# Row statistic of x from token rows, values ahead of q, and x landing beside the keys' weights in rows of 4096 B

## The diff under test

Three edits that belong together:

1. Chunk k of x's first half and chunk k of the keys' weights lie side by side in one tensor `first` and land in `FIRST`, an own place at 160 KB; chunks 1 to 7 come in one DMA of 512 KB with 4096 B per partition, chunk 0 in two of 256 KB. x's second half lands in `X_LATER` in four DMAs of 512 KB. Nothing waits for x's place any more.
2. The statistic comes from x once more, by token rows (`x_rows`, 4 MB in four DMAs of 1 MB, the last two issued once all of x is split). ScalarE squares each block of 128 tokens and accumulates the sum along the row into `SS`. The squares by chunk, GpSimd's sums, the ones products and the diagonals are gone. Both turns of the statistic come after all keys. ScalarE copies the first four key blocks out of PSUM, so that banks 0 to 3 are free.
3. The groups run V0, V1, V2, V3, Q; the turn of q follows Q at once. The splits of values 0 and 1 and of q's weights are put between the rounds of the keys.

The number of matmuls per group, and all that follows group U, stay as they were.

```diff
-TOKEN_GROUPS = ("V0", "V1", "V2", "Q", "V3", "V4", "U", "V5", "GV", "V6", "V7")
+TOKEN_GROUPS = ("V0", "V1", "V2", "V3", "Q", "V4", "U", "V5", "GV", "V6", "V7")
@@ sync
-            for k in range(KC):
-                load_x(k, 0)
-                sp.dma_start(W_RAW[k // 4][:, k % 4, :], weights[k // 4][:, tok(k % 4, HALF)])...
-            for k in range(KC):
-                load_x(k, 1)
+            sp.dma_start(FIRST[:, 0, 0, :], first[0][:, 0, :]).then_inc(x0_in, 16)
+            sp.dma_start(FIRST[:, 0, 1, :], first[0][:, 1, :]).then_inc(first_in[0], 16)
+            for k in range(1, KC):
+                sp.dma_start(FIRST[:, k, :, :], first[k]).then_inc(first_in[k], 16)
+            for i in range(KC // 2):
+                sp.dma_start(X_LATER[:, 2 * i:2 * i + 2, :], x_later[:, 2 * i:2 * i + 2, :])...
             for u in (U_V, U_V + 1):
                 load_unit(u)
+            for i in range(TB // 2):
+                if i == TB // 4:
+                    sp.wait_ge(x_lo, 2 * KC)
+                sp.dma_start(X_ROWS[:, 2 * i:2 * i + 2, :], x_rows[:, 2 * i:2 * i + 2, :])...
@@ gpsimd
-            (one squaring of chunk 0 and 14 additions of squares)
-            rstd(RS, SS, D, diag, 2)
+            rstd(RS, SS, D, x_summed, TB)
@@ scalar
             for k in range(KC):
                 x_split_hi(k, 0)
                 weight_hi(act, k // 4, k % 4)
-                if k:
-                    x_square(k, 0)
             for k in range(KC):
                 x_split_hi(k, 1)
-                x_square(k, 1)
-            weights_hi(act, U_V)
-            act.wait_ge(acc_added, 2 * KC - 1)
-            split_hi(SUM_HI[:, :], ACC[:, :]).then_inc(sum_hi, 1)
-            weights_hi(act, U_V + 1)
+            for f in range(4):
+                act.wait_ge(k_done, f + 1)
+                nc.scalar.activation(K_RAW[:, f, :], PS[:, f, :], ACT.Copy).then_inc(k_raw, 1)
+            weights_hi(act, U_V, U_V + 1)
+            for b in range(TB):
+                act.wait_ge(x_rows_in[b // 2], 16)
+                nc.scalar.activation(X_ROWS[:, b, :], X_ROWS[:, b, :], ACT.Square, accum_out=SS[:, b:b + 1])...
+            for i in range(HEADS):
+                keys_hi(i)
+                (after i = 3 values_hi(0), 4 weights_hi(U_Q), 5 weights_hi(U_Q + 1), 6 values_hi(1))
             values_hi(2)
+            values_hi(3)
             weights_hi(act, U_GVA)
             act.wait_ge(group_done, group_count("Q"))
             nc.scalar.activation(Q[:, :], PS[:, TOKEN_BANK["Q"], :], ACT.Copy, scale=R_OWN)...
-            values_hi(3)
             act.wait_ge(q_turned, 1)
@@ vector
-                dve.wait_ge(*((x_sq, i) if i else (acc_added, 1)))
-            dve.wait_ge(sum_hi, 1)
-            split_lo(SUM_LO[:, :], ACC[:, :], SUM_HI[:, :]).then_inc(sum_lo, 1)
-            diagonals(DG[:, :, :], blocks(PS[:, 6:8, :]...), TB, 0, SS)
             (the low parts in the same new order as on scalar; copy_r(1) after i = 3, not 1)
@@ tensor
-            (four ones products after keys(1, 0); the two turns before and within keys(1, 2))
             keys(1, 0) to keys(1, 3)
+            pe.wait_ge(k_raw, 4)
+            pe.wait_ge(wide_made, 1)
+            turn(lambda b: DG[:, b, :], 3, range(4), range(4)).then_inc(wide_turned, 1)
             token_group("V0", 0, U_V, U_V + 1, False)
+            pe.wait_ge(rows_copied, 1)
+            turn(lambda b: DG[:, b, :], 3, range(4), range(4, TB)).then_inc(wide_turned, 1)
             token_group("V1", 1, U_V, U_V + 1, False)
             token_group("V2", 2, U_V, U_V + 1, False)
-            pe.wait_ge(k_scaled, 4)
+            pe.wait_ge(rows_copied, 2)
+            token_group("V3", 3, U_V, U_V + 1, False)
+            pe.wait_ge(v_lo, 1)
             token_group("Q", OWN, U_Q, U_Q + 1)
-            pe.wait_ge(v_lo, 1)
-            token_group("V3", 3, U_V, U_V + 1, False)
             pe.wait_ge(v_lo, 2)
             pe.wait_ge(q_scaled, 1)
             turn(lambda f: Q[:, tok(f)], 1, range(4), range(4)).then_inc(q_turned, 1)
```

More of the change, by code:

```diff
@@ L122, in group_count, with build @@
     return TOKEN_GROUPS.index(name) + 1
[L125 removed]
+def build(nc, first, x_later, x_rows, x_own, mem_t, mem_rows, weights, small, w_spatial, v_gain, final_gain, y):
     base = (nc.sbuf_base + 31) // 32 * 32
@@ L250, in build @@
     mem_rows_in = sem("mem_rows_in")
-    x_in = [sem(f"x_in{k}") for k in range(KC)]
-    wk_in = [sem(f"wk_in{k}") for k in range(KC)]
+    x0_in = sem("x0_in")
+    first_in = [sem(f"first_in{k}") for k in range(KC)]
+    x_later_in = [sem(f"x_later_in{i}") for i in range(KC // 2)]
     unit_in = {p: sem(f"unit_in_{p}") for p in HI_KB}
@@ L544, in keys_hi @@
                 last.then_inc(k_hi, 1)
-            for i in range(2 * HEADS // 2):
-                keys_hi(i)
             def values_hi(b):
@@ L1184, in _ @@
             keys(1, 0, range(KC))
-            pe.wait_ge(made, 6)
-            pe.wait_ge(sum_lo, 1)
-            for half in range(2):
-                mm(PS[:, 6 + half, :], ONES[:, :], SUM_HI[:, halves[half]], start=True, stop=False)
-                last = mm(PS[:, 6 + half, :], ONES[:, :], SUM_LO[:, halves[half]], start=False, stop=True)
-            last.then_inc(sums_done, 1)
-            keys(1, 1, range(KC))
-            pe.wait_ge(made, 5)
-            pe.wait_ge(wide_made, 1)
-            turn(lambda b: DG[:, b, :], 7, range(4), range(4)).then_inc(wide_turned, 1)
-            keys(1, 2, range(4))
-            pe.wait_ge(rows_copied, 1)
-            turn(lambda b: DG[:, b, :], 7, range(4), range(4, TB)).then_inc(wide_turned, 1)
-            keys(1, 2, range(4, KC))
-            pe.wait_ge(rows_copied, 2)
+            keys(1, 1, range(KC))
+            keys(1, 2, range(KC))
             keys(1, 3, range(KC))
@@ L1570, in lay_out_units @@
             units[ff2_unit(g, c)] = unit_columns(w_ff2, g * HALF, c * HALF)
-    return np.stack([units[u] for u in range(N_UNITS)])
+    return units
 def kernel(**inputs):
@@ L1582 @@
     gains = [a[n].reshape(KC, P).T for n in ("norm_mix_g", "head_norm_g", "norm_cross_g", "norm_mem_g", "norm_ffn_g")]
+    units = lay_out_units(a["w_in"], a["w_out"], a["w_cq"], a["w_ckv"], a["w_co"], a["w_ff1"], a["w_ff2"])
+    keys = np.stack([units[k // 4][:, (k % 4) * HALF:(k % 4 + 1) * HALF] for k in range(KC)])
     shared = {
@@ L1585 @@
         "mem_rows": np.ascontiguousarray(a["mem"].reshape(MB, P, D).transpose(1, 0, 2)),
-        "weights": lay_out_units(a["w_in"], a["w_out"], a["w_cq"], a["w_ckv"], a["w_co"], a["w_ff1"], a["w_ff2"]),
+        "weights": np.stack([units[u] for u in range(U_V, N_UNITS)]),
         "small": np.ascontiguousarray(np.concatenate(gains + [a["b_spatial"].T], axis=1)),
```

134 lines of the change are left out of this document (63 added, 71 removed).

## The computation

```
xn   = x * rsqrt(mean(x*x) + eps) * g_mix
u, gv, q, k, v = split(xn @ w_in)                # gMLP u and gate, attention q, k, v
a    = head_rms(gelu(u) * (causal(w_sp) @ rms_norm(gelu(gv)) + b))
b    = head_rms(stick_breaking_attention(q, k, v))   # 8 heads of 64
h    = x + (concat(a, b) * g_head) @ w_out
h    = h + cross_attention(rms(h), rms(mem))         # 4 heads, 256 memory tokens
h    = h + relu(rms(h) @ w_ff1)^2 @ w_ff2            # hidden 4096
y    = rms(h) * g_final
```

## Baseline

| | |
|---|---|
| median of 3 runs | 358.6 us (357.95 to 358.74) |
| the profiled execution | 359.2 us, span of its slowest core (core 2) 357.5 us |
| spans of cores 0 to 7 | 355.5, 350.8, 357.5, 350.9, 356.4, 351.5, 355.0, 352.0 us |
| mean granted TensorE clock, cores 0 to 7 | 0.979, 0.991, 0.988, 0.991, 0.989, 0.988, 0.979, 0.988 |
| busy share, core 2 | TensorE 93%, its weight loads 79%, VectorE 76%, ScalarE 65%, GpSimd 15% |
| DMA | 73.72 MB, mean 206 GB/s, 8192 of 19558 packets are the 512 B runs of x |

### Profiler output for the unedited kernel

The page is one execution under the profiler, slowest core; times in us unless marked ns, Lnnn a source line. Parts: engine busy times, 40 slices in busy tenths (PEclk is TensorE's granted clock), DMA queues, the critical chain, the costliest instruction groups (busy, mean ns, idle before and its releaser), DMA issues.

```text
span 357.5 us, 4605 instructions; the slowest of 8 cores (350.8 to 357.5 us)
## 1 busy us (share of the span) xinstructions
PE 332.0 (93%) x1778; PEld 282.9 (79%) x1778; DVE 273.0 (76%) x292; ACT 233.9 (65%) x321; POOL 55.0 (15%) x55
## 2 busy tenths in 40 slices
PE   4899679999989999997999899999998999999992
PEld 3688368888868889997999697998776888888882
DVE  0789978993384698879884788868858977978763
ACT  3868604563665777576652687968679977787642
POOL 2458520000000073242501010000040000000001
PEclk9999999999999999999999999999998999999999
DMA  6998300724627331078109969939999999999901
GB/s 106 244 226 239 130 0 3 235 73 160 237 99 253 119 124 54 1 237 250 47 14 304 293 226 293 375 142 325 270 339 342 348 346 342 347 351 333 363 1 59
DMA packets 19558, 73.72 MB, mean 206 GB/s; under 512 B 1616, under 2 KB 9808, under 8 KB 11600
## 3 DMA queue, kind: packets, MB, share of 16 engines
q1 hardware_dynamic: 19392, 73.41, 62.6%
q10 hardware_dynamic: 144, 0.02, 0.1%
HBM read 72.90 MB, written 0.52 MB: 205 GB/s over the span
## 4 chain that ended last, share of the span: by engine, by line
PE 67%; DVE 13%; DMA 8%; ACT 5%; SPq 3%; issue 2%; POOL 1%; POOLq 0%; ACTq 0%; DVEq 0%
PE ps L1136 20%; PE ps L1138 20%; PE ps L1137 20%; DMA w_raw<-weights 8%; DVE w_lo L342 6%; PE ps L1142 4%; PE ps L1283 3%; SPq L399 2%; DVE xT_lo L320 2%; ACT w_hi L314 1%; SPq L395 1%; ACT xT_hi L315 1%; ACT x_squares L524 1%; PE ps L1225 1%; PE ps L1226 1%
## 5 line engine op out<-in xcount | busy, mean ns | idle before, releaser
L342 DVE TENSOR_TENSOR w_lo<-w_raw,w_hi 128x1024 fp32r<-128x1024 f32 (+2 forms) x96 | 146.3, 1556 | 27.7 <-ACT w_hi L314 27.7
L314 ACT ACTIVATE w_hi<-w_raw 128x1024 fp32r<-128x1024 f32 (+2 forms) x96 | 118.0, 1272 | 21.2 <-DMA w_raw<-weights 21.0
L1136 PE MATMUL ps<-w_hi,h_T 128*128 128x512 f32 x80 | 32.9, 412 | 2.6 <-DVE w_lo L342 2.2
L1136 PE MATMUL ps<-w_hi,xT_hi 128*128 128x512 f32 x80 | 31.4, 393 | 1.2 <-DVE w_lo L342 1.2
L1138 PE MATMUL ps<-w_hi,h_T 128*128 128x512 f32 x80 | 31.9, 398 | 0.0
L1137 PE MATMUL ps<-w_lo,h_T 128*128 128x512 f32 x80 | 31.8, 397 | 0.0
L1138 PE MATMUL ps<-w_hi,xT_lo 128*128 128x512 f32 x80 | 31.2, 390 | 0.0
L1137 PE MATMUL ps<-w_lo,xT_hi 128*128 128x512 f32 x80 | 31.2, 390 | 0.0
L320 DVE SCALAR_TENSOR_TENSOR xT_lo<-xT,gains_and_bias,xT_hi 128x512 fp32r<-128x512 f32 x16 | 20.7, 1328 | 9.9 <-POOL x_square_sums L443 6.7
L1136 PE MATMUL ps<-xT_hi,w_hi 128*128 128x512 f32 x60 | 24.0, 400 | 3.1 <-DVE xT_lo L320 2.3
L1136 PE MATMUL ps<-w_hi,ff_hidden_T 128*128 128x512 f32 x64 | 25.0, 390 | 0.0
(11 more groups left out here) (217 smaller groups left out, 760.3 us busy)
## 6 DMA issues: line engine op xcount, KB each, us to landing
w_raw<-weights SPq DMA_DIRECT2D x58, 1024.0 KB, 10.7
xT<-xt SPq DMA_DIRECT2D x16, 256.0 KB, 8.0
w_raw<-weights SPq DMA_DIRECT2D x8, 256.0 KB, 8.6
w_raw_A<-weights SPq DMA_DIRECT2D x1, 1024.0 KB, 5.8
w_raw_B<-weights SPq DMA_DIRECT2D x1, 1024.0 KB, 5.7
memT<-mem_t SPq DMA_DIRECT2D x1, 1024.0 KB, 5.6
mem_rows<-mem_rows SPq DMA_DIRECT2D x1, 1024.0 KB, 5.4
h<-x_own SPq DMA_DIRECT2D x1, 512.0 KB, 10.4
```

The source lines that it names most:

```text
L314: return nc.scalar.activation(out, src, ACT.Copy)
L342: dve.tensor_tensor(piece(W_LO, u, j), piece(W_RAW, u, j), f32(piece(W_HI, u, j)), ALU.subtract).then_inc(w_lo, 1)
L1136: mm(out, s_hi, m_hi, start=first, stop=False)
```

## On the chip

Faster: a run takes 2.9% less time than it did.

The changed kernel takes 348.1 us: in two comparisons, each beside the kernel before on the same chip, the ratio was 0.9708 (95% interval 0.9666 to 0.9749) and 0.9699 (0.9652 to 0.9746), with medians of 358.5 and 358.8 us before. Forecast were 350.8 us and a range of 346.5 to 355.0. So the sign is right, the time lies in the range, and the gain is 10.5 us where 7.8 was forecast.

What follows compares the result with a forecast made beforehand. TensorE, busy 93% of the span, was taken as the bound, so gains come from its pauses or instructions: 9.7 us gained up to V0 minus 1.9 given back is 7.8, from 358.6 to 350.8 us, range 346.5 to 355.0.

Steps and rivals of the forecast that it cites:

- The start: Before the first key product: it starts at 9.0 us instead of 9.51, bounds 9.5 and 7.5.
- the weights' first rows now lie beside x's: Rival at the first loads: the start comes much sooner, 349.3 down to 347.5 us; chance 0.15 for 347 to 349.5.
- The forecast as worked out: Whole kernel: the summed terms hold and the time is 349.5 to 352.5 us; chance 0.55.
- Chunk 0: First 12 key matmuls: 0.46 us each at first, 5.2 us in all, so chunk 1 starts at 14.2, not 15.61.
- And no wait: First half: VectorE's splits take 0.7 us, 1.4 per chunk against TensorE's 2.73, so TensorE does not wait.
- Second half, sums, diagonals, turns: Second half of the keys up to V0: gains of 3.2, 3.6, 1.0 and 0.5 us.
- Statistic in time: Before the first turn: rows land at 46.5 us, statistic ready at 52, needed by 55.3; nothing lost at 310 GB/s.
- After V0: V0 to U: U starts 36.4 us after V0 instead of 34.5, so 1.9 us are given back.
- the new wait before q's turn: Between Q and its turn: TensorE newly waits about 1.6 us, released by ScalarE.
- stretch at the lower clock: Rival after the pause before q's turn: 15 matmuls at the 1.2 GHz level cost 3.4 us; within a 0.23 chance.
- The rest as a block: From U's start to the end: all is unchanged and simply moves sooner with U, no gain or loss.
- partly given back: Rival after the start: cores' loads meet differently, 2 to 4 us lost, 353 to 355; chance 0.23 with rows somewhat late.

Runs made afterwards that it cites:

- run 3: Changed kernel with x's first half and the keys' weights read from the two old tensors, two 256 KB DMAs a chunk, same landing place: 352.6 us, ratio 0.9815.
- run 5: Changed kernel with fifteen 128x512 GpSimd additions put back beside the splits of x, into a tile nobody else reads then: 352.8 us, ratio 0.9816.
- run 6: Changed kernel with the first 2 MB of token rows loaded once more ahead of all row loads, which wait for it: 359.6 us, ratio 1.0015.
- run 2: Changed kernel with x and the keys' weights loaded as before (old tensors, 512 B runs), token-row statistic and new order kept: slowest core of a die 351.2 us.

## Review

### Why the prediction came out as it did

*The start: the term that was mis-sized.* "I take 9.0, nearer the row of the slowest core", bounded by 9.5 and 7.5. Measured 6.29 on core 2, 5.1 to 6.9 on all. The lower bound was itself too high: it was the best row of a kernel that read its first weights in the old way. I argued that the two loads keep order and bytes; run 3 shows that the place they are read from is worth 3 us. The rival that named the mechanism ("the weights' first rows now lie beside x's") got a chance of 0.15 and 347 to 349.5 us; the measured 348.1 lies in it. The forecast as worked out, 349.5 to 352.5, misses it; that the stated range holds it is owed to the room left for this rival.

*Chunk 0: also mis-sized.* 5.2 us were taken for 12 products at 0.46 us. On core 2 they went at full pace, 3.0 us. On cores 0, 1 and 7 the first four still took 0.46 us each by their starts, and all twelve 4.6 to 4.9 us. The rows of core 1:

```profile
6.91 2.04 PE L1163 MATMUL ps<-xT_hi,w_hi 128*128 128x512 f32 x4 [1.48 <-ACT w_hi L313]
8.75 1.91 PE L1166 MATMUL ps<-xT_lo,w_hi 128*128 128x512 f32 x4
```

What sets this pace is not shown. The prediction called it the 1.2 GHz pace, but core 1's granted clock reads 1.00 from 6 to 8 and from 8 to 10 us, as it does on core 2 before. "And no wait" failed: chunk 1 waited 0.77 us on core 2 for its low part, and 0.24 to 2.20 us on five of the eight cores, since TensorE was now ahead of the landing. Together the two terms were worth 5.5 us on core 2 where 1.4 stood in the sum; in the mean over the cores chunk 1 starts 4.3 us sooner (10.6 against 14.9).

*Second half, sums, diagonals, turns: right.* 8.5 measured for 8.3. The cause of one part is shown by a run: with GpSimd's additions back, run 5 takes 3.4 us more from chunk 1 to the first turn in the mean (44.3 against 40.9), where 3.2 stood in the sum for the long splits. The pause at the sums, the ones products and the turns among the keys, 5.1 us of the sum, are gone from the rows; no run puts them back one by one.

*Statistic in time: right, by another number.* Rows were to land at 46.5 at 310 GB/s and the statistic to be ready at 52; measured 44.3 and 49.3, at 310 to 373 GB/s. By the Trainium skill, page "SBUF — State Buffer", section "Summary: rules for kernel authors", a load from memory goes at about 358 GB/s; by this page the estimate for the rows is 41 us (12.1 MB from 7.5 us on); the windows at 310, 373 and 328 lie around that figure, and nearer it than the 232 of the earlier trace rows. But the turn, too, came 4 us sooner than forecast, so that only 1.7 us of the 4 us of slack are left; squares did wait for DMA. Run 6 shows the price beyond that slack, run 2 that the old landing spends it.

*After V0: right.* 36.31 us from V0 to U, 36.4 forecast (its terms add up to 36.2); the new wait before q's turn was 1.03 us on core 2, 1.6 forecast, and it was released by ScalarE's scaled copy. No stretch at the lower clock followed, as a rival had it: the granted clock reads 1.00 from 78 to 90 us.

*The rest as a block: right in the mean, not for one core.* From the first mask product to the end the mean over cores was 237.2 us before and 237.6 after, but single cores lie between 234.8 and 240.8. Which core has the long rest changes from profile to profile: core 2 before with 240.3, core 1 after with 240.8. Core 2's 12.2 us at U is above the mean over the cores, 11.0 at the first mask product; the median time fell by 10.5. Windows of core 1, then of core 3, same execution:

```profile
260.00:270.00 10.00, 10.00 (x40) 8.11 (x39) 9.32 (x6) 9.60 (x9) 0.00 (x0) 0.83 1.00 338
```

```profile
260.00:270.00 10.00, 10.00 (x47) 8.24 (x47) 10.00 (x6) 9.23 (x8) 0.00 (x0) 1.00 1.00 344
```

At a granted clock of 0.83 core 1 gets 40 products through where core 3 gets 47: 1.6 us in this window alone. Its span is 7.9 us longer, 2.0 of which it had at the first logits. The rival "partly given back" is right that the rest differs between cores by some us, but the long rest was there before the change too, and in the mean only 0.4 us were lost.

### What to carry to other kernels

When a transfer feeds the first instruction, its landing is a term of its own: a bound read from the old kernel holds only for the old source, so ask what changes in where its bytes are read, not only how many there are. An adder on GpSimd that looks free can more than double the time of VectorE's splits beside it; moving its work to an engine with slack pays twice. And a reordering should be followed to the split that stands behind it: here two small moves won 0.4 and 1.1 us alone between V0 and the first mask product, and together with a third 2.7.

### What the runs showed of the hardware beyond that

- The first 256 KB of weights, read from their own tensor, moved at most 123 GB/s from 4.0 to 7.6 us, with the DMA engines busy over half of the time; with rows beside x all slices of that time but one have over 100, and the most is 451. Packets of 2048 B of that first weight load took 466 ns in the mean on core 2 in run 3 (178 to 499 on the eight cores) and 96 ns after (84 to 96). In run 2, with the old source, they took 91 ns on core 3, the one core with an early start, and 158 to 432 on the others. Why is open: the pitch between rows in memory, the tensor's place and what other cores read at that moment all changed together.
- A pause of TensorE can cost more than its length. After 7.6 us it ran at 0.50 for 4 us (run 6). In run 5 a pause of 3.7 us ahead of chunk 1 on core 2 was followed by this window, while after the 2.4 us pause of the earlier trace rows the clock stayed at 1.00:

```profile
14.00:16.00 2.00, 2.00 (x6) 1.61 (x5) 2.00 (x4) 1.35 (x3) 0.58 (x2) 0.51 1.03 317
```

The length of the pause alone does not tell. Core 7 of the kernel before paused for 2.09 us ahead of chunk 1, and its granted clock was 0.64 from 12 to 14 us and 0.51 from 14 to 16; cores 5 and 6 after paused for 2.13 and 2.20 us at the same place and stayed at 1.00. The row of core 7:

```profile
12.62 0.80 PE L1136 MATMUL ps<-xT_hi,w_hi 128*128 128x512 f32 x1 [2.09 <-DVE w_lo L342]
```

- From 8 to 24 us five of the eight cores before have a mean granted clock of 0.79 to 0.89; in the profile after all eight have 1.00. On those cores a part of the earlier first turn may be clock, which the forecast, made for core 2, did not count; no run separates it.
